# Expert down weights loaded by 512 columns, the last round's pieces added one by one, scores on 64 rows, routing with held weights

**Profiler page.** One profiled execution on the slowest core, in us unless ns is written; L12 is line 12 of the kernel. 1 busy time (PEld: TensorE's weight loads), 2 busy tenths in 40 slices (PEclk: granted clock), 3 DMA queues, 4 the chain that ended last, 5 costly groups with the idle time before them and its releaser, 6 DMA issues.

```text
span 1540.1 us, 17844 instructions
## 1 busy us (share of the span) xinstructions
PE 1466.3 (95%) x6955; PEld 776.1 (50%) x6959; DVE 566.0 (37%) x861; ACT 160.9 (10%) x308; POOL 73.4 (5%) x85
## 2 busy tenths in 40 slices
PE   5899999999999999999999999999999999999994
PEld 3678886788554473444444433434434434434331
DVE  4663656666762461222222222222222212212246
ACT  1001201133320040000000000000000000000000
POOL 6900000000000000000000000000000000000000
PEclk9999999999999989999999999999999999999996
DMA  9999779669777568999999999999999999999993
GB/s 394 412 401 395 305 283 386 240 254 391 295 273 307 218 273 357 384 413 422 422 422 422 422 422 422 422 422 422 422 422 422 422 422 422 422 422 422 422 422 120
DMA packets 81306, 576.10 MB, mean 374 GB/s; under 512 B 10226, under 2 KB 10610, under 8 KB 11378
## 3 DMA queue, kind: packets, MB, share of 16 engines
q1 hardware_dynamic: 78480, 568.36, 90.1%
q10 hardware_dynamic: 2788, 7.21, 1.2%
HBM read 573.18 MB, written 2.10 MB: 374 GB/s over the span
## 4 chain that ended last, share of the span: by engine, by line
PE 77%; DMA 15%; DVE 3%; ACT 1%; issue 0%; SPq 0%; POOL 0%; DVEq 0%
PE ps L1447 24%; DMA ring<-in_w_down 14%; PE ps L1010 11%; PE ps L1473 8%; PE ps L1421 8%; PE ps L1321 7%; PE ps L1412 6%; PE ps L1036 4%; PE ps L1156 1%; PE ps L1134 1%; PE ps L1029 1%; PE ps L1211 1%; DMA ring<-in_w_mod 1%; PE ps L1145 1%; PE ps L1019 0%; PE ps L1338 0%
## 5 line engine op out<-in xcount | busy, mean ns | idle before, releaser
L1447 PE MATMUL ps<-ring,keyval 128*64 128x512 f32 x1384 | 383.6, 594 | 0.0
L1447 PEld LDWEIGHTS ps<-ring,keyval 128*64 128x64 f32 x1384 | 120.1, 137 | 200.7 <-issue 197.0
L1010 PE MATMUL ps<-featT,ring 128*128 128x256 f32 x928 | 215.8, 388 | 5.3 <-DVE featT L1570 3.5
L1473 PE MATMUL ps<-ring,work 128*64 128x512 f32 x640 | 174.7, 604 | 22.8 <-DMA ring<-in_w_down 22.8
L2059 DVE TENSOR_SCALAR keyval<-ps,cols 128x128 f32<-128x128 f32 x256 | 87.5, 404 | 295.1 <-PE ps L1421 295.1
L1010 PEld LDWEIGHTS ps<-featT,ring 128*128 128x128 f32 x928 | 177.8, 195 | 31.0 <-issue 4.7
L2038 DVE TENSOR_TENSOR featT<-featT,ps 128x512 f32<-128x512 f32 x112 | 75.6, 685 | 208.8 <-PE ps L1412 208.8
L1421 PEld LDWEIGHTS ps<-work,queryT 128*128 128x128 f32 x1024 | 122.8, 192 | 36.8 <-issue 36.8
L1421 PE MATMUL ps<-work,queryT 128*128 128x128 f32 x1024 | 126.3, 277 | 1.4 <-DVE work L2047 1.4
L1412 PE MATMUL ps<-keyval,work 128*128 128x512 f32 x240 | 120.0, 612 | 0.0
L1447 PE MATMUL ps<-bias,keyval 128*64 128x512 f32 x264 | 116.9, 595 | 0.0
(11 more groups left out here) (304 smaller groups left out, 1243.7 us busy)
## 6 DMA issues: line engine op xcount, KB each, us to landing
ring<-in_w_gate SPq DMA_DIRECT2D x92, 1024.0 KB, 20.8
ring<-in_w_up SPq DMA_DIRECT2D x81, 1024.0 KB, 21.4
ring<-in_w_down SPq DMA_DIRECT2D x80, 1024.0 KB, 19.3
ring<-in_w_ada SPq DMA_DIRECT2D x64, 1024.0 KB, 7.4
ring<-in_w_in SPq DMA_DIRECT2D x40, 1024.0 KB, 9.9
ring<-in_w_mod SPq DMA_DIRECT2D x32, 1024.0 KB, 13.7
bias<-in_w_down SPq DMA_DIRECT2D x31, 1024.0 KB, 18.5
g1b<-in_w_up SPq DMA_DIRECT2D x30, 1024.0 KB, 22.9
```

Of the source, the lines that this page charges most:

```text
L1010: return mm(ps[:, b, half * SEQ:(half + 1) * SEQ], lhsT, featT[:, k, :], start=first and half == 0, stop=final, skip_group_check=True)
L1447: last = mm(ps[e * WIN:(e + 1) * WIN, m, :], x_pair[:, k, e * WIN:(e + 1) * WIN], slots[pair_slot(j + e, first)][:, kk * BN:(kk + 1) * BN] ...
L1473: last = mm(ps[e * WIN:(e + 1) * WIN, 2 + n, :], hidT[:, k * P + e * WIN:k * P + (e + 1) * WIN], slots[pair_slot(j + e, first)][:, n * BN: ...
```

**Starting point.**

| | us |
|---|---|
| median of 3 runs | 1541.56 (1540.85 to 1541.98) |
| the profiled execution | 1542.09 |
| its span | 1540.1 |

**Reference program.**

```python
def hybrid_mixer(h, ...):      # h: 256 x 2048
    proj = h @ w_in            # 5144 columns: queries, keys, values, gates
    o_a = banded_window_attention(qa, ka, va, 128, slopes[:HA], sinks)   # 8 heads, 2 key groups
    o_cmp, o_slc = nsa_compressed_and_selected(...)                      # 8 heads, 2 key groups
    o_win = banded_window_attention(qb, kb_w, vb_w, 512, slopes[HA:])
    o_b = g[..., 0:1] * o_cmp + g[..., 1:2] * o_slc + g[..., 2:3] * o_win
    o_c = stick_breaking_attention(qc, kc, vc)
    return (concat(group_rms(o_a), group_rms(o_b), group_rms(o_c)) * mix_gain) @ w_out

def hierarchical_moe(h, ...):
    pg = softmax(xt @ w_rg + b_rg);  g_sel = argmax(pg);  p_group = max(pg)      # 4 groups
    pe = softmax(le_sel);  top_p, top_e = top_k(pe, 2)                           # 8 experts of the group
    gate = p_group * top_p / sum(top_p)
    y = (silu(x @ w_gate[e]) * (x @ w_up[e])) @ w_down[e]                        # 2048 -> 512 -> 2048
    out = sum over the token's two experts of gate * y

# the layer
h = layer_norm(x) * (1 + sc1) + sh1;  x = layer_norm(alpha * x + (1 + g1) * mixer(h), ln1_g, ln1_b)
h = layer_norm(x) * (1 + sc2) + sh2;  x = layer_norm(alpha * x + (1 + g2) * moe(h), ln2_g, ln2_b)
```

**Change tried.** It has five parts. A down load takes 512 columns of all 512 rows of an expert, where it took all 2048 columns of 128 rows, and the down products run by columns outside and by rows inside. In the last pair each 512-column piece is gated, scattered and added as soon as its products end. The softmax scores of a batch come from two heads of either key group, on the 64 rows of the group. The router products hold the 36 weight columns and stream the tokens, in two column groups that a further product adds up; the row sums for the second gate are made in two halves. The top two experts are found by counting, with all pairs of the eight compared at once.

```diff
 def pair_unit(j):
-    quarter, r = divmod(j - 16, 2)
-    return "down", r, quarter
+    part, r = divmod(j - 16, 2)
+    return "down", r, part
...
             def load(j, p, q, freed=None):
                 if what == "down":
-                    off = sp.snap((p * 2 + which) * DE + quarter * P)
-                    src = w_down[bass.ds(off, P), :]
-                    dst = slot
+                    off = sp.snap((p * 2 + which) * DE)
+                    src = w_down[bass.ds(off, DE), quarter * BN:(quarter + 1) * BN].rearrange("(k p) n -> p k n", p=P)
+                    dst = slot.rearrange("p (k n) -> p k n", n=BN)
...
+                    act.wait_ge(route_mm, 1)
+                    sc.copy(route_parts[0:PARTS, 0, :], ps[0:PARTS, 0, 0:P]).then_inc(part_taken, 1)
-            act.wait_ge(g2_sum, 1)
-            sc.activation(g2b[:], psf[:, 4 * BN:8 * BN], ACT.Identity, bias=1.0).then_inc(g2_taken, 1)
+            for half, bank in ((0, 4), (1, 2)):
+                act.wait_ge(g2_sum, half + 1)
+                sc.activation(g2b[:, half * 2 * BN:(half + 1) * 2 * BN], psf[:, bank * BN:(bank + 2) * BN], ACT.Identity,
+                              bias=1.0).then_inc(g2_taken, 1)
...
             def scores(b):
-                for h in range(4):
-                    q = queryT[:, g, tiles + h, :]
-                    mm(psf[:, h * 256:(h + 1) * 256], q[:, P:2 * P], keyT[:, ktile, :], start=True, stop=True)
-                    last = mm(psf[:, 2 * BN + h * P:2 * BN + (h + 1) * P], q[:, 0:P], keyT[:, ktile, 0:P],
-                              start=True, stop=True)
-                last.then_inc(s_done, 1)
+                def operands(i):
+                    g = i // 2
+                    rows = slice(g * HD, (g + 1) * HD)
+                    return queryT[rows, g, tiles + 2 * (b % 2) + i % 2, :], keyT[rows, ktile, :]
+                def last_queries(i):
+                    q, k = operands(i)
+                    return mm(psf[:, i * 256:(i + 1) * 256], q[:, P:2 * P], k, start=True, stop=True)
+                def first_queries(i):
+                    q, k = operands(i)
+                    return mm(psf[:, 2 * BN + i * P:2 * BN + (i + 1) * P], q[:, 0:P], k[:, 0:P], start=True, stop=True)
+                first_queries(2)
+                last_queries(0)
+                first_queries(3).then_inc(upper_keys, 1)
+                last_queries(1)
+                last_queries(2)
+                pe.wait_ge(upper_keys, b + 1)
+                first_queries(0)
+                last_queries(3).then_inc(s_done, 1)
+                first_queries(1).then_inc(s_done, 1)
...
             def route(c, n):
                 pe.wait_ge(x1T_copied, 4 * c + n + 1)
+                if n == 0:
+                    mm(ps[:, c, 0:P], ident[:], gbw_wide[:, :, 24:32], start=True, stop=False, skip_group_check=True)
                 for k in range(4 * n, 4 * n + 4):
-                    last = mm(ps[:, c, 0:NG + NE], featT[:, k, c * P:(c + 1) * P], wr[:, k, :],
-                              start=k == 0, stop=k == KC - 1)
+                    at = k % 2 * 64
+                    last = mm(ps[at:at + NG + NE, c, 0:P], wr[:, k, :], featT[:, k, c * P:(c + 1) * P],
+                              start=False, stop=k >= KC - 2, skip_group_check=True)
+            def fold_parts(c):
+                pe.wait_ge(part_taken, c + 1)
+                mm(ps[:, c, 384:384 + NG + NE], route_parts[0:PARTS, c, :], two_parts[0:PARTS, :],
+                   start=True, stop=True).then_inc(folded, 1)
+            def gate_row_sums(half):
+                for n in (0, 1):
+                    f = slice((2 * half + n) * BN, (2 * half + n + 1) * BN)
+                    last = mm(ps[:, (4, 2)[half] + n, :], ones[:], g2b[:, f], start=True, stop=True)
+                last.then_inc(g2_sum, 1)
...
+            pe.wait_ge(dve_freed, ada_done(5))
+            pe.wait_ge(y_taken, 4 * TB)
+            gate_row_sums(0)
             turn_rows(1, 0)
             turn_rows(1, 1)
+            fold_parts(0)
             route(1, 0)
             turn_rows(1, 2)
             route(1, 1)
             turn_rows(1, 3)
             route(1, 2)
             route(1, 3).then_inc(route_mm, 1)
-            pe.wait_ge(dve_freed, ada_done(5))
-            pe.wait_ge(y_taken, 4 * TB)
-            for n in range(4):
-                last = mm(ps[:, 4 + n, :], ones[:], g2b[:, n * BN:(n + 1) * BN], start=True, stop=True)
-            last.then_inc(g2_sum, 1)
+            fold_parts(1)
+            gate_row_sums(1)
...
+            def flush_piece(w, n):
+                pe.wait_ge(gated, 4 * w + (n + 1))
+                mm(ps[:, FLUSH_BANKS[n], :], scatter[:, 0:P], y_gated[:, n * BN:(n + 1) * BN],
+                   start=True, stop=True).then_inc(flush_full, 1)
+                mm(ps[:, 2 + n, :], scatter[:, P:2 * P], y_gated[:, n * BN:(n + 1) * BN],
+                   start=True, stop=True).then_inc(flush_full, 1)
...
                 pe.wait_ge(hidT_ready, q + 1)
-                for k in range(DE // P):
-                    j = 16 + 2 * k
+                if first:
+                    pe.wait_ge(g2_taken, 2)
+                for n in range(4):
+                    j = 16 + 2 * n
                     for e in (0, 1):
                         pe.wait_ge(full[pair_slot(j + e, first)], q * PAIR_FULL + pair_value(j + e, first))
-                    for n in range(4):
-                        if k == 0 and not first:
-                            pe.wait_ge(sum_taken, q * 8 + (n - 3))
+                    if not first:
+                        pe.wait_ge(sum_taken, q * 8 + (n - 3))
+                    for k in range(DE // P):
                         for e in (0, 1):
-                            last = mm(ps[e * WIN:(e + 1) * WIN, 2 + n, :],
-                                      hidT[:, k * P + e * WIN:k * P + (e + 1) * WIN],
-                                      slots[pair_slot(j + e, first)][:, n * BN:(n + 1) * BN],
-                                      start=k == 0, stop=k == DE // P - 1)
+                            product = mm(ps[e * WIN:(e + 1) * WIN, 2 + n, :],
+                                         hidT[:, k * P + e * WIN:k * P + (e + 1) * WIN],
+                                         slots[pair_slot(j + e, first)][:, k * BN:(k + 1) * BN],
+                                         start=k == 0, stop=k == DE // P - 1)
+                    if last and n:
+                        flush_piece(0, n - 1)
+                if last:
+                    flush_piece(0, 3)
-            pe.wait_ge(g2_taken, 1)
             pair_pe(0, 0, 0, True)
-            with pe.Fori(1, PAIRS) as p:
+            with pe.Fori(1, PAIRS - 1) as p:
                 pair_pe(p, 0, p)
-            flush_pe(0)
+            pair_pe(PAIRS - 1, 0, PAIRS - 1, last=True)
...
+            # VectorE: logits of the second half, then the choice by counting
+            dve.wait_ge(route_mm, 2)
+            dve.tensor_copy(route_parts[0:PARTS, 1, :], ps[0:PARTS, 1, 0:P]).then_inc(part_taken, 1)
+            dve.wait_ge(folded, 2)
             less_mean(1)
...
-            first_max(T(6, EPG), EPG, v1, T(7, EPG), T(4, EPG), i1)
-            st(dve.scalar_tensor_tensor(out=T(8, EPG), in0=T(7, EPG), scalar=MASKED, in1=T(6, EPG), op0=ALU.mult, op1=ALU.add))
-            first_max(T(8, EPG), EPG, v2, T(9, EPG), T(4, EPG), i2)
+            st(dve.tensor_tensor(level, other, own, ALU.is_ge))
+            st(dve.tensor_tensor(above, other, own, ALU.is_gt))
+            st(dve.tensor_tensor(level, level, earlier[:].unsqueeze(1).broadcast_to(square), ALU.mult))
+            st(dve.tensor_tensor(above, above, level, ALU.max))
+            st(dve.tensor_reduce(T(4, EPG), above, AX.X, ALU.add))
+            st(dve.tensor_scalar(T(8, EPG), T(4, EPG), 2.0, None, ALU.is_lt))
+            over_groups(T(2, NE), T(8, EPG)).then_inc(rtab_ready, 1)
...
             # VectorE: the flush
+                gate_piece(0)
+                gate_piece(1)
+                add_piece(0)
+                gate_piece(2)
+                add_piece(1)
+                gate_piece(3)
+                add_piece(2)
+                add_piece(3)
```

More of the change, by code:

```diff
@@ L291, in build @@
         sel = work[:, 3840:4096].rearrange("p (c e s) -> p c e s", c=TB, e=2)
+        above, level = (work[:, at:at + TB * EPG * EPG].rearrange("p (c i j) -> p c i j", c=TB, i=EPG)
+                        for at in (3840, 3840 + TB * EPG * EPG))
         selg = work[:, 4096:4352].rearrange("p (c e s) -> p c e s", c=TB, e=2)
@@ L333, in build @@
         ssq = sb("ssq", [P, TB, 3])
+        earlier = sb("earlier", [P, EPG, EPG])
+        two_parts = sb("two_parts", [P, NG + NE])
         csq = sb("csq", [P, TB, 3])
@@ L388, in build @@
         rexp_in, rexp_out = sem("rexp_in"), sem("rexp_out")
-        x_full, x_taken, sum_full, sum_taken, sel_ready, e_ready, hid_ready, y_done = (
```

(93 more changed lines are left out.)

88 lines of the change are left out of this document (38 added, 50 removed).

**Outcome.** Run time went up by 0.73%.

| | us |
|---|---|
| before, median of 4 runs | 1541.77 (1540.85 to 1543.66) |
| after, median of 4 runs | 1553.49 (1551.92 to 1554.34) |
| ratio, 95% interval | 1.0073 (1.0056 to 1.0091) |
| span of the profiled execution, before and after | 1540.1 and 1550.8 |

A forecast was written before the change was run, and what follows sets the result against it. The experts' weight stream was taken as the limit from about 600 to 1508 us, TensorE before that. The sum was 1541.6 - 15 saved + 22 for extra packets = 1549 us, range 1524 to 1559.

The forecast's parts named there:

- The stream sets the time: From about 600 to 1508 us expert weights stream at 421 to 423 GB/s; savings outside it and stream lengthening count whole.
- The sign: Whole kernel, faster or slower than before: chances 0.34 for faster, 0.11 for the same, 0.55 for slower.
- The 15 us of savings: Ahead of and behind the weight stream: 6 us from scores, 3 us from routing, 6 us from the tail.
- The cost of a packet: Down loads: an estimated 8 ns per packet beyond its bytes, 1 to 15 ns left open; 0.19 us on a load.
- The term: Down loads in the weight stream: 2 KB runs instead of 8 KB add 24 us over 128 loads, perhaps 22.
- the 2 us that had been taken off: Down loads: 24 us for 128 loads was put at perhaps 22, counting only where the stream is the limit.
- The rival: Down loads: extra packets overlap and cost nothing, the 15 us remain, 1527 us; chance of faster 0.34.
- Scores: Attention score products, ahead of the stream: records on 64 rows instead of 128, with the short ones, save 6 us.
- Routing: Router, ahead of the stream: narrower weights and fuller TensorE save 3 us of ScalarE's 3.32 us wait for logits.
- The choice by counting: VectorE's shorter top-2 in routing: saves nothing, as ScalarE's exponent comes later.
- The tail: After the stream, last pair: three of four output pieces gated, scattered and added under the loads save 6 us.

**Why the prediction was right.**

**The main cause.** The kernel got slower, from 1541.77 to 1553.49 us, because a down load now reads runs of 2 KB of HBM instead of 8 KB, which makes four packets of one. While down weights move, the stream falls from 422 to 387 GB/s with the DMA engines busy all the time. With only the array of the down weights laid out so that a load is again 8 KB a partition, the changed kernel took 1528.97 us and not 1553.49; with 2 KB runs alone put into the old kernel it took 1568.76 us and not 1541.45. The two give 24.5 and 27.3 us for the runs. Everything else in the change together saves 12.5 us (1541.45 to 1528.97). It is the length of the runs and not their place: with each load's 2 KB runs packed into one dense 1 MB block the changed kernel took 1556.58 us, at 386 to 389 GB/s in the down loads.

**The stream sets the time.** It was said that the experts' weights stream at the DMA engines' limit, so that every microsecond on either side of the stream counts whole and so does a longer load. It was said to stream so from about 600 us on; in fact it moved 372 GB/s between 610 and 640 us and 423 only from 660 us on. And TensorE, which was said to be busy about 97% before that, was busy 78 us of the first 100. The conclusion held all the same: gains of 9.5 us ahead of the stream and 6.3 us behind it and a stream longer by 26.7 us add up to the difference of the spans within 0.2 us, and with 8 KB runs, where the experts began 8.8 us sooner than in the old kernel, the stream took the same time (930.7 us against 930.4).

**The size and the sign.** The forecast was 1549 us, with 0.55 for slower; measured were 1553.5. By the medians the 4.5 us come about half from each side of the sum: the runs cost 24.5 us where 22 were put, and the rest of the change saved 12.5 where 15 were put. The sign hung on the cost of a packet. The 15 us of savings are outweighed from 4.9 ns a packet on (128 loads of 24 further packets an engine), and the estimate left 1 to 15 ns open. That slower was the likelier side follows from it; that the size came so near is in part luck.

**The cost of a packet.** A packet is here one contiguous run: with 8 KB runs a down load is 128 packets, with 2 KB runs 512. An estimate of 8 ns, with 1 to 15 left open, was drawn from two queues of the kernel before; the stream gives 9.4. A load of 1 MiB is 8 packets of 8 KB an engine at 422 GB/s, 310.6 ns each, or 32 packets of 2 KB at 387 GB/s, 84.7 ns each, and (4 x 84.7 - 310.6) / 3 = 9.4 ns. Runs of 4 KB at 410 GB/s give 159.8 ns, and 2 x 159.8 - 310.6 = 9.1 ns (8.3 to 9.9 for the 409 to 411 that its stretches show), so the cost is in proportion to the packets. Spread over the whole stream it is a little less: 26.4 us longer than with 8 KB runs is 8.6 ns for each of 3072 further packets an engine, and 8.6 us longer with 4 KB runs is 8.4 ns for each of 1024. The term was put at 22 us and the stream got 26.7 us longer. What was too small is the cost of a packet: 9.4 ns and not 8, 0.226 us on a load and not 0.19, 28.9 us on 128 loads and not 24. Of these, 2.2 us don't show in the stream, about the 2 us that had been taken off without a row for it; which loads they are was not looked at. The estimate went by the busy shares of the two queues. By that measure the 49152 new packets took 12.2 ns each (91.9% of 1550.8 us against 90.1% of 1540.1, on 16 engines), since with short packets the shares count more than the time that passes; so the measure is a rough one. The rival, that further packets overlap and cost nothing (1527 us), fell: within 2 us that is the time that the changed kernel has with long runs.

The Trainium skill, page "DMA: Bandwidth & Descriptors", section "Why small descriptors are slow (HBM only)", names a fixed overhead of about 3 cycles a packet on the DMA engine's own bus between its read and its write side. At the 850 MHz that the same page has for the fabric (section "Specifications") this would be 3.5 ns, an estimate; the runs show 9.1 to 9.4 ns, so the measurement decides, and only the kind of cost agrees. The 408.7 GB/s that the same page, in its section on the iDMA fabric, has for a lone stream of 1 MiB loads in 4 KiB rows agrees with this case: 409 to 411 GB/s while loads in 4 KB runs moved.

**Scores.** Products on 64 rows were to save 6 us. The change reached the end of the output projection 6.9 us sooner, but not all of that is theirs. From the start of the first score product to the start of the last the kernel took 177.5 us before and 173.8 after, 3.7 us less, with some scores at half clock. In the run with 8 KB runs, which has the same scores at full clock, it took 170.5, 7.0 us less, and the records themselves went from 14.7 and 9.2 us to 9.4 and 7.9, so the mechanism is worth what was taken. The other 3.2 us of the 6.9 were gained where the change does next to nothing: 2.0 ahead of the first score and 1.2 behind the last. The 2.0 vary from execution to execution and are no doing of the change. Over the six traces the first score starts at 151.9 and 152.0 us where the DMA moved 409 GB/s in the first 100 us, at 153.1 with 406, and at 153.8 to 154.2 with 401 to 403, and the changed kernel's code, which is the same here whatever the layout of the down weights, is found at both ends of this. The clock granted there goes with it less well (0.98, 0.95, 0.97, and 0.91 to 0.93).

**Routing.** 3 us were taken, 4.0 measured, less 1.4 that the gather lost at the lower clock: 2.6. Before, the last 16 router records took 3.47 us at half clock (32 of the first half took 3.66 at full clock); after, 16 took 1.38 us. The step that was mis-sized is the narrower weights: on the first half, at full clock in both kernels, they save 1.7 us (3.66 to 1.94), but row sums of the gate, 2.0 us, now run in that place, and the second half's last 16 records would have taken an estimated 1.8 us at full clock in the old form (half of 3.66). Most comes from the clock, 0.50 from 560 to 565 us before and 1.00 from 548 to 554 us after. This belongs to the change and is no chance: while the second half is routed, the clock is 0.50 in both traces with the old routing and 1.00 in all four with the new. Which part of the new routing keeps it up, the row sums or the form of the products, was not tested. The 1.4 us that the gather lost have their start here too: the row sums had filled TensorE's time until the rank products (0.28 us idle before), and now it waits 2.64 us there for VectorE. The choice by counting was said to save nothing, since ScalarE's exponents come later: VectorE waited 1.75 us for them before and 1.72 after.

**The tail.** For adding the last pair's output piece by piece 6 us were taken, and 6.3 measured in the changed kernel. Of these, 5.0 lie behind the last product, where the pieces were to save (11.5 to 6.5 us); the other 1.3 come from the last products, which end 5.4 us behind the last byte and not 6.7 (before, they ran at a clock of 0.50 from 1504 to 1510 us). With 8 KB runs the same 5.0 us were gained, but the whole tail gained only 3.9: the last byte came sooner, and TensorE waited 3.87 us for VectorE to gate the first piece and did the next products at a clock of 0.57, so that its last products ended 7.7 us behind the last byte.

**What to carry to other kernels.**

Before a load is cut in another direction, look at the length of its contiguous runs and multiply the new packets per DMA engine by some 9 ns: it counts in full where the stream is the limit, as here; what it costs where the stream is not the limit no run here shows. If a consumer wants columns of a weight matrix, lay the matrix out by blocks so that a partition's part of a load stays one long run; here this turns a loss of 0.7% into a gain of 0.9%. And price a change stage by stage, since a good saving in three stages can be hidden by one cost in the fourth.

**What the runs showed of the hardware.**

- A further packet costs 9.1 to 9.4 ns at the rates of the down loads, 8.4 to 8.6 by the length of the whole stream: 422 GB/s with packets of 8 KB, 410 with 4 KB, 387 with 2 KB, on 16 engines that are busy throughout. Whether a 2 KB run lies in a dense 1 MB block or 8 KB from the next makes no difference (386 to 389 GB/s in both).
- With short packets the DMA share reads 1.05 and not 1.01. A share over 1 is thus no sign of more work done; the GB/s beside it are what to read.
- The granted clock falls after gaps of a few us: behind a wait of 2.6 us the changed kernel's rank products ran at 0.55 and its first gather, after 1.0 us more, at 0.68, and the gather's 32 records took 5.20 us against 3.81. It does not fall at the same point each time: with 4 KB runs the rank products, behind the same wait, still ran at full clock (0.39 to 0.41 us a pair against 0.61), and the gather at 0.53, in 6.64 us.
- SyncE's issues hold it longer for shorter runs: 12.0 us for the eight down loads of a pair with 8 KB runs, 17.5 with 4 KB, 25.1 with 2 KB.
